# Two projection chunks change place around the read-out and the key scores of the recurrent rounds

### What is the reference?

```python
def rwkv7_scan(r, decay, k, v, a_vec, b_vec):
    def step(state, inp):
        r_t, w_t, k_t, v_t, a_t, b_t = inp
        sa = jnp.einsum('bhij,bhj->bhi', state, a_t)
        state = (state * w_t[:, :, None, :] + sa[..., None] * b_t[:, :, None, :]
                 + v_t[..., None] * k_t[:, :, None, :])
        return state, jnp.einsum('bhij,bhj->bhi', state, r_t)

def rwkv7_time_mix(...):
    ...
    w = -jax.nn.softplus(-(w0 + jnp.tanh(xw @ w1) @ w2)) - 0.5
    decay = jnp.exp(-jnp.exp(w.astype(jnp.float32)))
    a = jax.nn.sigmoid(a0 + (xa @ a1) @ a2)
    g = jax.nn.sigmoid(xg @ g1) @ g2
    ...
    y = rwkv7_scan(rh, decay.reshape(B, S, H, N), kh, vh, -kk, kk * ah)
```

### Which lines change?

In each round chunk 13 is issued ahead of the read-out and chunk 14 between the read-out and the key scores; both stood behind the key scores. The gates of pair k + 2 (in the last rounds, the output gate) now come straight behind the key scores.

```diff
                 if after:
                     b_scores(k + 1)
                 project(k, 12)
+                project(k, 13)
                 if here:
                     readout(k)
+                project(k, 14)
                 if after:
                     k_scores(k + 1)
-                project(k, 13)
-                project(k, 14)
                 if k + 2 < NHP:
                     gates(k + 2)
                     project(k, 15)
                 if before:
                     output_gate(k - 1)
```

### Where does the old version spend its time?

The page is one execution under the profiler, slowest core; times in us unless marked ns, Lnnn a source line. Parts: engine busy times, 40 slices in busy tenths (PEclk is TensorE's granted clock), DMA queues, the critical chain, the costliest instruction groups (busy, mean ns, idle before and its releaser), DMA issues.

```text
span 1776.3 us, 35886 instructions
## 1 busy us (share of the span) xinstructions
PE 1742.2 (98%) x15388; PEld 1351.7 (76%) x15388; DVE 904.2 (51%) x1567; ACT 742.5 (42%) x1285; POOL 202.2 (11%) x172
## 2 busy tenths in 40 slices
PE   7999999999999999999999999999999999999999
PEld 2746666666478888888888888888887788888887
DVE  6825555554454444333556656656656544444321
ACT  6434444442243322222565665565655532222211
POOL 0033434431100000000111111111110000000000
PEclk8999999999999999999999999999999999999999
DMA  3321111122133444433323222222222233333332
GB/s 118 108 64 45 33 33 33 30 65 66 60 122 130 131 130 131 147 100 95 98 86 89 84 81 75 84 84 84 84 84 72 72 95 95 95 98 101 99 95 95
DMA packets 59173, 155.00 MB, mean 87 GB/s; under 512 B 7223, under 2 KB 24167, under 8 KB 59016
## 3 DMA queue, kind: packets, MB, share of 16 engines
q1 hardware_dynamic: 58920, 152.63, 27.7%
q10 hardware_dynamic: 96, 0.07, 0.0%
HBM read 150.51 MB, written 11.61 MB: 91 GB/s over the span
## 4 chain that ended last, share of the span: by engine, by line
PE 92%; DVE 4%; ACT 2%; issue 1%; DMA 1%; POOL 1%; SPq 0%; ACTq 0%; DVEq 0%; POOLq 0%
PE bank L617 89%; PE bank L620 2%; DVE f L2277 1%; DVE f L2192 0%; DVE r L2106 0%; DMA f<-xT 0%; ACT f L1683 0%; ACT r L1368 0%; ACT f L1685 0%; DMA f<-stream 0%; DMA f<-const 0%; DVE r L1784 0%; DVE f L1795 0%; DVE f L1836 0%; DVE f L2256 0%
## 5 line engine op out<-in xcount | busy, mean ns | idle before, releaser
L617 PE MATMUL bank<-r 128*128 128x512 f32 x5424 | 1253.3, 391 | 2.4 <-DVE r L2106 1.0
L617 PEld LDWEIGHTS bank<-r 128*128 128x128 f32 x5424 | 1012.8, 188 | 220.9 <-issue 6.2
L617 PE MATMUL bank<-f 64*64 64x64 f32 (+6 forms) x9532 | 457.2, 279 | 25.7 <-DVE f L1808 5.1
L1784 DVE TENSOR_TENSOR r<-f,r 128x1024 fp32r<-128x1024 f32 x222 | 284.0, 1279 | 362.5 <-ACT r L1368 362.3
L617 PEld LDWEIGHTS bank<-f 64*64 64x64 f32 (+3 forms) x9532 | 291.3, 138 | 184.7 <-issue 113.3
L1368 ACT ACTIVATE r<-f 128x1024 fp32r<-128x1024 f32 x222 | 232.4, 1048 | 146.6 <-PE bank L617 141.5
L2464 POOL TENSOR_TENSOR r<-f,r 128x512 fp32r<-128x512 f32 x48 | 67.0, 1396 | 807.3 <-ACT r L1672 807.3
L1651 ACT ACTIVATE r<-f 128x512 fp32r<-128x512 f32 x44 | 27.8, 632 | 215.6 <-DVE f L2145 215.6
L2175 DVE TENSOR_TENSOR f<-bank,f 128x512 f32<-128x512 f32 x72 | 56.1, 779 | 74.7 <-PE bank L617 72.1
L1683 ACT ACTIVATE f<-bank,f 128x512 f32<-128x512 f32 x48 | 33.0, 688 | 101.4 <-PE bank L617 100.7
L1648 ACT ACTIVATE f<-f 128x512 f32<-128x512 f32 x44 | 27.8, 632 | 110.5 <-DVE f L2135 110.5
(11 more groups left out here) (117 smaller groups left out, 926.8 us busy)
## 6 DMA issues: line engine op xcount, KB each, us to landing
f<-stream SPq DMA_DIRECT2D x246, 512.0 KB, 3.6
bias_copies<-bias_rows SPq DMA_DIRECT2D x48, 192.0 KB, 3.8
f<-xT SPq DMA_DIRECT2D x16, 256.0 KB, 3.9
f<-lora_out SPq DMA_DIRECT2D x16, 128.0 KB, 2.6
f<-bias_copies SPq DMA_DIRECT2D x64, 32.0 KB, 2.4
f<-bias_copies SPq DMA_DIRECT2D x32, 64.0 KB, 2.2
outT<-f SPq DMA_DIRECT2D x8, 256.0 KB, 4.5
f<-const SPq DMA_DIRECT2D x1, 576.0 KB, 3.7
```

The source lines that it names most:

```text
L617: return nc.tensor.matmul(out, lhsT, rhs, start=start, stop=stop, skip_group_check=True)
L1784: TT(r(lo_at(q), 1024), f(O_RAW + panel_of(q) % RAW * 1024, 1024), rf(hi_at(q), 1024), ALU.subtract).then_inc(s["w_lo"], 1)
```

### What were the times without the change?

| | us |
|---|---|
| median of 3 runs | 1776.81 (1776.52 to 1778.47) |
| the profiled execution, its own time | 1778.38 |
| its span in the profile | 1776.3 |
| TensorE matmul busy | 1742.2 (98%) |
| TensorE weight loads busy | 1351.7 (76%) |
| VectorE busy | 904.2 (51%) |
| ScalarE busy | 742.5 (42%) |
| GpSimd busy | 202.2 (11%) |

### What happened to the run time?

Run time stayed within half a per cent, up by 0.42%.

The changed kernel takes 1785.41 us (median of 5, 1783.46 to 1785.92) against 1777.05 us before (5, 1776.52 to 1778.47). The ratio is 1.0042, with a 95% interval from 1.0030 to 1.0053: slower by 8.4 us. The profiled execution has a span of 1783.9 us, 7.6 us more than before.

What follows compares the result with a forecast made beforehand. TensorE was taken to set the pace in the recurrent rounds. Mask waits of 9.9 and 0.8 us, less 1.5 us of issue gaps, gave 9.2 us more: 1786.0 us, between 1780.5 and 1789.5, with 88% on slower by over 0.2%.

Steps and rivals of the forecast that it cites:

- That TensorE sets the pace, and only idle time can change: Recurrent rounds: the same matmuls run, so what counts is whether TensorE has work at every hand-over; largest named wait 3.3 us.
- 1.4 us of wait in each of seven rounds: Between key scores and gates, k from -1 to 5: TensorE idles until both masks have read the banks; 9.9 us in all.
- 0.8 us in the round where the output gate follows the key scores and waits for one mask: Round 6: the output gate waits for one mask alone, about 1.29 / 2 plus hand-over, 0.8 us.
- The chunk behind the gates still covers ScalarE's sigmoid: Behind the gates: chunk 15 still covers the sigmoid, so no cost was added there.
- Nothing ahead of the read-out or the key scores needs cover: Before read-out and key scores: state copies and b masks finish in time, so chunks moved there hide no wait.
- 1.5 us of the gaps without a releaser given back: TensorE's issue gaps, 190 to 490 us: of 3.3 us, 1.5 us return as new pauses let the instruction side catch up.
- The way to the other side: Read-out, key scores and gates: hidden waits avoided, masks end under queued work, issue gaps vanish; 1774 us, no separate chance given.

### Why was the prediction right, and where one step was wrong?

The main cause is an uncovered wait. The gates write the two banks that hold the key scores, so TensorE has to wait until VectorE has masked both. Two projection chunks used to run in that time. With both moved ahead, TensorE idles 11.2 us on the masks' line in the recurrent rounds, in eight pieces. 3.1 us come back from gaps in which TensorE had waited for nothing that the profile shows, and 0.2 us from the transitions' copies: 7.9 us by the rows, 8.4 us by the medians (1777.05 to 1785.41 us). The prediction was 1786.0 us, from 9.2 us on top of 1776.8 us.

**That TensorE sets the pace, and only idle time can change.** Right. TensorE is busy 1742.3 us after and 1742.2 us before.

**1.4 us of wait in each of seven rounds, from the masks' start just behind the key scores to the first weight loads of the gates.** Right, a little small: the trace shows 1.47 to 1.50 us a round, 10.4 us in all where 9.9 us were forecast (seven times 1.41 us, written as 1.4). A round's wait is 1.29 us of masks and 0.15 us from their end to the gates' first matmul, plus what passes between the last key score and the masks' start. That the masks are the cause was also shown with TensorE's order untouched: doubling them alone in the kernel before brought a wait of 6.6 us on their line and made it 8.7 us slower. And each chunk behind the key scores hides its 0.86 us: with one left there, the wait was 0.6 us a round, 4.2 us in all.

**0.8 us in the round where the output gate follows the key scores and waits for one mask.** Right, 0.79 us.

**The chunk behind the gates still covers ScalarE's sigmoid.** Right: TensorE's waits on ScalarE's line are 1.0 us before and after.

**Nothing ahead of the read-out or the key scores needs cover.** For the key scores this held. For the read-out it was wrong, and this is the step that failed. It looked at semaphore waits, and there the kernel before has one, of 0.2 us near 449 us. But TensorE also stood still up to 1.0 us in the read-out without a releaser, and a chunk ahead of the read-out removes most of that. With a single chunk moved to between the read-out and the key scores, the gaps without a releaser stayed at 4.5 us and the kernel took 1782.25 us; with a single chunk moved ahead of the read-out, 1.3 us of them were left and it took 1778.18 us.

**1.5 us of the gaps without a releaser given back, since the new pauses let the instruction side catch up.** The size was half of what came, 3.1 us, and the reason was wrong. With the masks doubled and TensorE's order untouched there were pauses of up to 1.0 us in seven rounds, and the gaps stayed, at 4.6 us. They follow the place of a chunk and not the pauses behind the key scores. The return was 1.8 us larger than forecast (with the 0.2 us) and the wait 0.5 us longer (11.2 against 10.7 us), so by the rows the sum of 9.2 us was 1.3 us too high. That the total came within 0.6 us of the 1785.41 us measured is in part luck.

**The way to the other side**, that the early chunks keep hidden waits away and the masks end under queued work, has one half of truth. The first part happens, for 3 us. The second does not: nothing is queued between the key scores and the gates that does not write their banks.

What makes the gaps was not tested by a run of its own, but the traces point to the loading of TensorE's instructions. An instruction queue, q8 in the profile, moves packets of about 16 KB, 68 of them between 120 and 490 us in the kernel before. The view below has the stretch from 322 to 334 us in 40 slices of 0.3 us, with a digit where a packet starts. It spans the gap of 0.87 us that ends at 329.63 us:

```profile
DMA  0002000000000000200000000000020000000000
q8 instruction: 3, 0.05, 2.0%
```

The third starts at 330.95 us, 1.3 us behind the end of the gap. The kernel before has nine gaps without a releaser between 125 and 490 us. Six of them are at least 0.27 us long and end behind 160 us, and every one of these six has such a packet 1.25 to 1.41 us behind its end. The packet ahead of each had ended 1.3 to 1.5 us before TensorE went on.

The gaps also keep their place in the count of instructions. The six stand ahead of TensorE's matmul records 1475, 2484, 3620, 5764, 6645 and 7907, counted from 0. In the changed kernel and the four experiments, every gap of over 0.45 us without a releaser stands at one of these numbers, twelve in all, and eleven of them have a packet 1.2 to 1.4 us behind (smaller ones, up to 0.44 us, also stand elsewhere). At number 3620 the gap was 0.60 to 1.01 us in the three kernels with no chunk moved ahead of the read-out, and at most 0.25 us in the three with one.

So a gap looks like the time by which the next instructions come too late where very small matmuls stand in a row. A chunk takes 0.86 us for four matmuls and gives them that time if it stands ahead. No run moved the borders of the instruction packets alone, so this is argued and not shown. The Trainium skill, in "Runtime: NRT & Kernel Launch", section "Instruction fetch mechanics", says that crossing from one fetched block of instructions to the next is mostly hidden. The trace agrees as far as "mostly" goes: in the kernel before, six of the 68 packets follow a gap of 0.27 to 1.01 us.

### What carries over to other kernels?

Independent filler work is worth its length where it stands between the last use of a shared buffer and its next writer, and there it pays up to the reader's time (here 1.29 us of masks and the hand-overs) and no more. Before moving such work, read for every hand-over on its new and old side what would end last without it. Also look for gaps without a releaser inside long rows of tiny instructions, and compare them with the packets of the instruction queue: one large matmul group ahead of such a row was worth about 3 us here, which the semaphore waits do not show. Two chunks behind the key scores, of 1.72 us, cover a wait of 1.47 us with little to spare; taking one away costs 0.6 us a round.

### What was not expected of the hardware?

TensorE's granted clock reacts to a pause that is only a little longer. Behind the pauses of 1.47 to 1.50 us of the changed kernel it stayed at 1.00, the level of 2.4 GHz, in all seven rounds. With the masks doubled as well, the pauses were 2.7 us, and behind them it fell to 0.50, the level of 1.2 GHz, in four of the seven rounds (the ones whose gates start at 133.45, 303.7, 348.5 and 395.5 us), and stayed at 1.00 in the other three (at 175.8, 217.0 and 260.9 us). At 303.7 and 395.5 us it fell only after the matmuls had begun again: it was 1.00 from 395.50 to 395.95 us and 0.50 from 396.05 to 397.00 us. So in these four rounds 1.2 us more of waiting cost another 1.05 to 1.57 us in matmuls at the lower level. The Trainium skill, in "TensorE: Matmul & The Clock Gate", section "What's actually happening", states that the clock falls to the lower level after idleness and rises with activity. The four rounds agree; the three others show that a pause of this length does not always do it.

The larger gaps without a releaser stand at the same matmul numbers in one kernel after the other, nearly always with a packet of the instruction queue 1.2 to 1.4 us behind them. All gaps of the kind sum to 4.2 us in the rounds before and to 1.1 us in the changed kernel.
